# Loading half an expert weight tile by rows instead of by columns, in a one-core hybrid layer with a mixture of experts

## The chip, the core and the metric

The kernel runs on one core of a Trainium2 chip. The metric is the device time of one execution in microseconds. TensorE (PE) does the matrix products, VectorE (DVE) and ScalarE (ACT) the elementwise work, GpSimd (POOL) a little; SyncE (SP) issues nearly all DMA transfers, which 16 DMA engines carry out.

## The reference

One layer on 256 tokens of width 1024 in float32: an SSD branch and a "fox" attention branch from one large projection, merged and added to the stream; a cross attention to a memory of 256 rows; then a mixture of 32 experts, each token going to 4:

```
h = h + merged @ w_out
h = h + memory_cross_attention(rms_norm(h), rms_norm(mem), w_cross_q, w_cross_kv, w_cross_o)
h = h + moe_ffn(rms_norm(h), w_router, b_router, w_expert_in, b_expert_in, w_expert_out, b_expert_out)
return rms_norm(h, norm_final_g)

def expert_block(xb, e):
    hgl = xb @ w1[e] + b1[e]                     # w1[e]: 1024 x 2048
    glu, lin = minimum(hgl[:, :1024], 7), clip(hgl[:, 1024:], -7, 7)
    return (glu * sigmoid(1.702 * glu) * (lin + 1)) @ w2[e] + b2[e]     # w2[e]: 1024 x 1024
```

All weights of all 32 experts have to come from HBM: 32 times 12 MB, some 402 MB of the 471 MB that the kernel moves.

## The kernel before, in words

The program has two parts.

The first part is a list of 256-column weight units (`units`): each is a 1024x256 block of a weight matrix, 1 MB. SP loads unit u into one of two raw buffers (`load(u)`, L330 to L333; the wait at L332 holds it until DVE is done with unit u-2, by `w_lo_ready`), as 1024 runs of 1 KB. ACT makes the rounded part `w_hi` (L999), DVE the rest `w_lo` (L1284), and PE multiplies with both (`project`, L549 to L568, 48 matmuls a unit). The last units are called out 0 to 3, ck 1 to 3 (keys of the cross attention), cq 0 to 3 (queries), cv 0 to 3 (values) and co 0 to 3 (its output).

The second part is the loop over experts ("items"). An expert's weights come as 6 chunks of 2 MB; `e_chunk` (L312) views a chunk as 128 rows of 4096 floats (16 KB), each row for one partition. Ten slots in SBUF hold chunks; a slot is two neighbouring pages of 2048 floats in each of the 128 partitions (`e_slot`, L318, `PAGE` = 2048). PE uses the chunks in order; when it has used one it adds to `e_used`, and SP issues the `refill` of that slot (L390 to L394), a whole chunk by one transfer over 128 partitions.

The first ten chunks are loaded during the end of the first part, as their pages come free. They are loaded in halves, by `piece(n, h)` (L335 to L338): slot n, half h, 1 MB, 20 pieces in all. Both halves add 16 to the same semaphore `e_loaded[n]`, and PE waits until it shows 32, so only the slot as a whole is waited for. The order is written out in SP's program and everything in it goes into one queue:

- one piece behind each of the loads of out 3, ck 1, ck 2, ck 3, cq 0, cq 1, cq 2 and cq 3 (slots 0, 1, 2 and 6; `ahead`, L358 to L364);
- one piece ahead of and one behind the load of cv 2 (slot 4), the first after PE has finished cq 3;
- one behind the load of co 2 and one behind that of co 3 (slot 3); the load of co 2 first waits for the cross attention's last product (`xo_psum`);
- then both pieces of slot 7, and after DVE's last `w_lo` both of slot 8;
- after PE's last projection both of slots 5 and 9;
- then the two small loads `b2` (L387, 32 partitions) and `gfin` (L400), and then the refills.

Of the kernel before, what the change touches and what calls it, by code (L numbers as in the profile page):

```python
# [32 lines left out]
CHUNKS = 6  # L33
# [12 lines left out]
def layer_program(nc, x, mem, norm_mix_g, w_in, conv_w, conv_b, dt_bias, a_log, d_skip, ssd_norm_g,  # L46
# [52 lines left out]
    with ExitStack() as ctx:  # L99
# [3 lines left out]
        def sem(name):  # L103
            return ctx.enter_context(nc.semaphore(name))


        PAGE = 2048
# [3 lines left out]
        def page(n, count=PAGE, at=0):  # L111
            return arena[:, n * PAGE + at:n * PAGE + at + count]
# [185 lines left out]
        e_loaded = [sem(f"e_loaded{s}") for s in range(SLOTS_W)]  # L298
# [13 lines left out]
        def e_chunk(expert, s):  # L312

            if s < 4:
                return w_ein[0, expert, 256 * s:256 * (s + 1), :].rearrange("(p c) n -> p (c n)", c=2)
            return w_eout[0, expert, 512 * (s - 4):512 * (s - 3), :].rearrange("(p c) n -> p (c n)", c=4)

        def e_slot(b):  # L318

            return page(W_AT[b], 2 * PAGE)  # L320
# [5 lines left out]
        def _(sp_):  # L326
            for half in range(2):
                cols = slice(512 * half, 512 * (half + 1))
# [5 lines left out]

            def piece(n, h):  # L335

                cols = slice(PAGE * h, PAGE * (h + 1))
                sp_.dma_start(e_slot(n)[:, cols], e_chunk(n // CHUNKS, n % CHUNKS)[:, cols]).then_inc(e_loaded[n], 16)  # L338

            load(0)  # L340
            load(1)
# [9 lines left out]
            for u in range(2, unit("out", 3)):  # L351
                load(u)
                if u < 6:
                    rows = slice(32 * (u - 2), 32 * (u - 1))
# [4 lines left out]
            for u in range(unit("out", 3), unit("cv", 1)):  # L359
                load(u)  # L360
                if ahead:
                    if ahead[0] == (6, 0):
                        sp_.wait_ge(a_lo_ready, SPLIT["u2"] + 4)
                    piece(*ahead.pop(0))  # L364
            load(unit("cv", 1))
            sp_.wait_ge(w_done, 2 * unit("cq", 3) + 2)
            piece(4, 0)
            load(unit("cv", 2))
            piece(4, 1)
            for u in range(unit("cv", 3), unit("co", 2)):  # L370
                load(u)
# [45 lines left out]
            for tb in range(TB):  # L417
                for half in range(2):
                    cols = slice(512 * half, 512 * (half + 1))
# [1254 lines left out]
```

## Time and profile before

| what | us |
|---|---|
| three runs | 1382.94, 1383.07, 1380.01 |
| median | 1382.94 |
| the profiled execution, its own time | 1382.94 |
| its span | 1381.1 |
| PE busy | 1315.6 |
| the cross attention with its projections, from PE's start on out 0 to the first item | 311.5 to 462.7 |
| items | 462.7 to 1381 |

The profile cuts the span into 40 slices and gives for each how busy an engine was, in tenths, and what the DMA engines moved. PE is at nine tenths nearly everywhere. The DMA engines are half busy in the first part and full from the 16th slice on, at about 428 GB/s. A chain of waits, followed back from the end, shows which of the two held the other up.

### The profile page before, as it was taken

The numbers are of one execution on the slowest core, as the hardware profiler recorded it, in microseconds if no ns is written. First come the engines' busy times: TensorE is split into PE (matmuls) and PEld (weight loads), VectorE is DVE, ScalarE is ACT, GpSimd is POOL, SyncE is SP. The second block draws the span as 40 slices with busy tenths as digits, with TensorE's granted clock in tenths as the row PEclk, the third lists the DMA queues.
The fourth block names the chain that finished last, engine by engine and source line by source line (L and its number), as shares of the span: only waits on it lengthen the run. The fifth ranks groups of instructions, "written<-read, shape, count | busy, mean of one in ns | idle before, by whom it ended". The sixth has DMA issues, their size and how long they took to land.

```text
span 1381.1 us, 18128 instructions
## 1 busy us (share of the span) xinstructions
PE 1315.6 (95%) x7448; PEld 730.7 (53%) x7448; DVE 427.4 (31%) x810; ACT 364.4 (26%) x558; POOL 34.6 (3%) x57
## 2 busy tenths in 40 slices
PE   6999999999999999999999989999899998899997
PEld 6999999999999433333333333333333333333332
DVE  5775657576553311211121112111112111121111
ACT  5854446644443211111111111111111111111111
POOL 2001200001001000000000000000000000000000
PEclk8999999999999999999999999999999999999999
DMA  7545443359747799999999999999999999999995
GB/s 234 158 152 152 138 139 122 123 183 322 272 169 291 284 403 428 428 428 429 427 430 428 428 429 428 429 428 427 428 429 427 431 426 428 430 426 432 426 431 222
DMA packets 97515, 471.01 MB, mean 341 GB/s; under 512 B 8332, under 2 KB 69912, under 8 KB 71608
## 3 DMA queue, kind: packets, MB, share of 16 engines
q1 hardware_dynamic: 97232, 470.19, 84.5%
q8 instruction: 40, 0.66, 0.2%
q10 hardware_dynamic: 232, 0.07, 0.0%
q14 instruction: 11, 0.09, 0.0%
HBM read 469.19 MB, written 1.05 MB: 340 GB/s over the span
## 4 chain that ended last, share of the span: by engine, by line
PE 69%; DMA 28%; ACT 1%; DVE 1%; issue 0%; ACTq 0%; DVEq 0%; SPq 0%
DMA arena<-in_w_expert_in 28%; PE ps L909 17%; PE ps L936 11%; PE ps L566 7%; PE ps L567 7%; PE ps L568 7%; PE ps L861 3%; PE ps L877 3%; PE ps L557 1%; PE ps L559 1%; PE ps L558 1%; PE ps L869 1%; PE ps L885 1%; PE ps L922 1%; PE ps L918 1%; PE ps L770 1%
## 5 line engine op out<-in xcount | busy, mean ns | idle before, releaser
L909 PE MATMUL ps<-arena 128*64 128x512 f32 x2048 | 456.5, 598 | 43.8 <-DMA arena<-in_w_expert_in 43.3
L909 PEld LDWEIGHTS ps<-arena 128*64 128x64 f32 x2048 | 144.4, 137 | 350.2 <-issue 263.4
L1633 DVE TENSOR_SCALAR arena<-ps 128x512 f32<-128x512 f32 x32 | 22.1, 692 | 686.0 <-PE ps L909 686.0
L936 PE MATMUL ps<-arena 128*64 128x512 f32 x1024 | 226.8, 595 | 0.0
L566 PE MATMUL ps<-A_hi,w_hi 128*128 128x256 f32 x576 | 168.1, 292 | 5.6 <-DVE A_lo L1251 4.3
L567 PE MATMUL ps<-A_lo,w_hi 128*128 128x256 f32 x576 | 165.0, 286 | 0.0
L568 PE MATMUL ps<-A_hi,w_lo 128*128 128x256 f32 x576 | 164.9, 286 | 0.0
L1284 DVE TENSOR_TENSOR w_lo<-w_raw,w_hi 128x1024 fp32r<-128x1024 f32 x120 | 142.7, 1231 | 58.6 <-ACT w_hi L999 58.2
L936 PEld LDWEIGHTS ps<-arena 128*64 128x64 f32 x1024 | 70.7, 137 | 135.7 <-issue 135.7
L1215 ACT ACTIVATE arena<-arena 128x512 f32<-128x512 f32 x32 | 20.1, 630 | 462.9 <-DVE arena L1633 462.9
L999 ACT ACTIVATE w_hi<-w_raw 128x1024 fp32r<-128x1024 f32 x120 | 119.9, 1047 | 25.1 <-DMA w_raw<-in_w_out 7.2
L566 PEld LDWEIGHTS ps<-A_hi,w_hi 128*128 128x128 f32 x576 | 112.6, 195 | 8.1 <-issue 6.8
L567 PEld LDWEIGHTS ps<-A_lo,w_hi 128*128 128x128 f32 x576 | 112.8, 196 | 0.1
L568 PEld LDWEIGHTS ps<-A_hi,w_lo 128*128 128x128 f32 x576 | 112.6, 195 | 0.0
L1222 ACT ACTIVATE arena<-ps 128x512 f32<-128x512 f32 x32 | 19.1, 597 | 243.8 <-PE ps L936 243.8
L877 PE MATMUL ps<-arena 64*128 64x512 f32 x264 | 65.6, 615 | 0.7 <-ACT arena L1222 0.7
L861 PE MATMUL ps<-arena 128*64 128x512 f32 x264 | 63.9, 605 | 0.2 <-DVE arena L1601 0.2
L1609 DVE TENSOR_TENSOR arena<-ps,prm 128x512 f32<-128x512 f32 x33 | 22.8, 692 | 75.2 <-PE ps L869 75.2
L877 PEld LDWEIGHTS ps<-arena 64*128 64x128 f32 x264 | 22.7, 186 | 43.1 <-issue 41.5
L1208 ACT ACTIVATE arena<-ps 128x512 f32<-128x512 f32 x33 | 19.7, 597 | 82.5 <-PE ps L861 82.5
L1215 ACT ACT_TABLE_LOAD x32 | 41.1, 1283 | 0.9 <-issue 0.3
L861 PEld LDWEIGHTS ps<-arena 128*64 128x64 f32 x264 | 16.0, 136 | 43.5 <-issue 43.1
(305 smaller groups left out, 1344.0 us busy)
## 6 DMA issues: line engine op xcount, KB each, us to landing
arena<-in_w_expert_in SPq DMA_DIRECT2D x120, 2048.0 KB, 39.5
arena<-in_w_expert_out SPq DMA_DIRECT2D x62, 2048.0 KB, 42.9
w_raw<-in_w_in SPq DMA_DIRECT2D x32, 1024.0 KB, 5.4
arena<-in_w_expert_in SPq DMA_DIRECT2D x16, 1024.0 KB, 9.8
w_raw<-in_w_cross_kv SPq DMA_DIRECT2D x8, 1024.0 KB, 7.4
w_raw<-in_w_ssd_branch SPq DMA_DIRECT2D x4, 1024.0 KB, 5.3
w_raw<-in_w_fox_branch SPq DMA_DIRECT2D x4, 1024.0 KB, 5.4
w_raw<-in_w_out SPq DMA_DIRECT2D x4, 1024.0 KB, 5.3
```

The source lines that it names most:

```text
L566: mm(o, w_hi[:, s, k, :], a_hi[:, k, :], start=(k == 0), stop=False)
L567: mm(o, w_hi[:, s, k, :], a_lo[:, k, :], start=False, stop=False)
L568: last = mm(o, w_lo[:, s, k, :], a_hi[:, k, :], start=False, stop=(k == KT - 1))
L861: last = mm(ps[64 * half:64 * (half + 1), 2, :], sel[:, 64 * tb:64 * (tb + 1)], xtok[:, tb, 512 * half:512 * (half + 1)], start=(tb == 0), ...
L877: last = mm(ps[:, 4 + 2 * tb + half, :], sgT[rows, tb * P:(tb + 1) * P], ys[rows, :], start=False, stop=bool(each), skip_group_check=True)
L909: last = mm(ps[64 * half:64 * (half + 1), b, :], xg_cols[:, 2 * (s % 2) + c, s // 2, :], w[:, at:at + 512], start=False, stop=(s == 3 and ...
L936: last = mm(ps[64 * half:64 * (half + 1), 3, :], at_cols[:, c, s - 4, :], w[:, at:at + 512], start=(s == 4 and c == 0), stop=(s == 5 and c ...
L999: A(w_hi[:, p % 4, :, :], raw_w[u % 2][:, :, j * P:(j + 1) * P], ACT.Copy).then_inc(w_hi_ready, 1)
L1215: A(sig, glu, ACT.Sigmoid, scale=ALPHA).then_inc(sig_ready, 1)
L1284: V_.tensor_tensor(w_lo[:, p % 4, :, :], raw_w[u % 2][:, :, j * P:(j + 1) * P], w_hi[:, p % 4, :, :].bitcast(f32), ALU.subtract).then_inc( ...
L1609: V_.tensor_tensor(xgT.rearrange("p (m a j) -> p m a j", m=4, a=2), ps[:, 2, :].rearrange("p (m a j) -> p m a j", m=4, a=2), prm[:, 136:14 ...
L1633: V_.tensor_scalar(glu, ps[:, 0, :], LIMIT, None, ALU.min).then_inc(glu_ready, 1)
```

## The change

`piece` splits a slot's tile by partitions (rows) and no longer by columns. Before, half h was the columns 2048h to 2048h+2047 in all 128 partitions: 128 runs of 8 KB. Now half h is the whole 16-KB row in the 64 partitions 64h to 64h+63: 64 runs of 16 KB. The number of pieces, their bytes, their order, their waits and their semaphores stay. Each piece now writes into both pages of its slot.

```diff
             def piece(n, h):
 
-                cols = slice(PAGE * h, PAGE * (h + 1))
-                sp_.dma_start(e_slot(n)[:, cols], e_chunk(n // CHUNKS, n % CHUNKS)[:, cols]).then_inc(e_loaded[n], 16)
+                rows = slice(64 * h, 64 * (h + 1))
+                sp_.dma_start(e_slot(n)[rows, :], e_chunk(n // CHUNKS, n % CHUNKS)[rows, :]).then_inc(e_loaded[n], 16)
```

On SP, behind the loads of out 0 to 3 (`w_raw<-in_w_out`), the instructions now stand like this (`arena` is the memory that holds the slots, 128x2048 or 64x4096 the partitions and floats in each):

```order
 L333 DMA w_raw<-in_w_out 128x8x256 x4
-L338 DMA arena<-in_w_expert_in 128x2048
+L338 DMA arena<-in_w_expert_in 64x4096
 L333 DMA w_raw<-in_w_cross_kv 128x8x256
-L338 DMA arena<-in_w_expert_in 128x2048
+L338 DMA arena<-in_w_expert_in 64x4096
 L333 DMA w_raw<-in_w_cross_kv 128x8x256
```

Loads and pieces alternate as they did; only the shape of a piece is another. The end of the preload, on SP too, from the load of co 3 (`w_raw<-in_w_cross_o`) to the two small loads:

```order
 L333 DMA w_raw<-in_w_cross_o 128x8x256
-L338 DMA arena<-in_w_expert_in 128x2048 x5
-L338 DMA arena<-in_w_expert_out 128x2048 x2
-L338 DMA arena<-in_w_expert_in 128x2048 x2
+L338 DMA arena<-in_w_expert_in 64x4096 x5
+L338 DMA arena<-in_w_expert_out 64x4096 x2
+L338 DMA arena<-in_w_expert_in 64x4096 x2
 L387 DMA arena<-in_b_expert_out 32x1024
```

Nine pieces stand in a row there, before and now. Nothing moves on the other engines.

## Rows read from the trace of the kernel before

**Rows 1.** The page, the span in 40 slices: PE busy in tenths; DMA GB/s.
```profile
PE   6999999999999999999999989999899998899997
...
GB/s 234 158 152 152 138 139 122 123 183 322 272 169 291 284 403 428 428 428 429 427 430 428 428 429 428 429 428 427 428 429 427 431 426 428 430 426 432 426 431 222
```

**Rows 2.** Busy time by stage: stretch, its us, each engine, clock, DMA share, GB/s.
```profile
311.50:462.70 151.20, 149.62 (x1148) 140.82 (x1146) 77.97 (x132) 63.69 (x92) 9.85 (x8) 1.00 0.73 262
...
353.60:376.80 23.20, 23.20 (x195) 23.20 (x194) 10.14 (x9) 9.26 (x11) 0.00 (x0) 1.00 0.81 274
...
500.00:755.00 255.00, 255.00 (x1192) 92.02 (x1190) 43.98 (x100) 37.63 (x58) 0.00 (x0) 1.00 1.01 428
755.00:1381.00 626.00, 575.55 (x2622) 200.02 (x2618) 94.54 (x212) 87.59 (x135) 0.00 (x0) 0.99 0.98 417
```

**Rows 3.** PE's waits from 311 us on: total us, times, longest.
```profile
PE ps L909 <- DMA arena<-in_w_expert_in: 43.3, 36, 2.6
PE ps L770 <- issue: 0.8, 1, 0.8
```

**Rows 4.** The chain that ended last, in order of time: start, us, what.
```profile
482.45 7.02 PE ps L936 x32
...
758.88 36.72 DMA arena<-in_w_expert_in
```

**Rows 5.** SP's timeline, 317 to 470 us: start, us, line, transfer, count.
```profile
320.44 0.37 SPq L333 DMA_DIRECT2D w_raw<-in_w_cross_kv  x1
...
363.51 6.13 SPq L333 DMA_DIRECT2D w_raw<-in_w_cross_kv  x2
...
416.40 0.37 SPq L333 DMA_DIRECT2D w_raw<-in_w_cross_o  x1
...
443.23 0.81 SPq L338 DMA_DIRECT2D arena<-in_w_expert_out  x2
...
466.54 3.74 SPq L394 DMA_DIRECT2D arena<-in_w_expert_out  x2
```

**Rows 6.** DMA issues at 320:322, 331:334, 363:365 us: KB, us to landing.
```profile
w_raw<-in_w_cross_kv SPq DMA_DIRECT2D x1, 1024.0 KB, 7.7
...
w_raw<-in_w_cross_kv SPq DMA_DIRECT2D x1, 1024.0 KB, 8.3
...
w_raw<-in_w_cross_kv SPq DMA_DIRECT2D x1, 1024.0 KB, 7.4
```

**Rows 7.** DMA in a load (324.5:326.5), then in pieces (448:454).
```profile
DMA packets 689, 0.70 MB, mean 352 GB/s; under 512 B 1, under 2 KB 689, under 8 KB 689
...
DMA packets 341, 2.53 MB, mean 422 GB/s; under 512 B 33, under 2 KB 33, under 8 KB 33
```

**Rows 8.** DMA in 33:37, 0.1 us a slice; the small transfer issued at 30 us.
```profile
DMA  9999999999998991603000000000000000000000
GB/s 389 369 399 389 389 379 389 389 410 379 399 359 277 215 205 21 103 0 62 0 0 0 0 0 0 0 0 0 0 0 0 0 0 0 0 0 0 0 0 0
...
b1raw<-in_b_expert_in SPq DMA_DIRECT2D x1, 128.0 KB, 5.7
```

**Rows 9.** Timelines: DVE, PE on cv 0; ACT, DVE, PE on co 3.
```profile
372.64 2.36 DVE L1284 TENSOR_TENSOR w_lo<-w_raw,w_hi 128x1024 fp32r<-128x1024 f32 x2 [3.40 <-ACT w_hi L999]
...
378.16 0.47 PE L557 MATMUL ps<-w_hi,B_hi 128*128 128x256 f32 x1
...
427.65 2.01 ACT L999 ACTIVATE w_hi<-w_raw 128x1024 fp32r<-128x1024 f32 x2 [3.42 <-DMA w_raw<-in_w_cross_o]
...
428.74 2.36 DVE L1284 TENSOR_TENSOR w_lo<-w_raw,w_hi 128x1024 fp32r<-128x1024 f32 x2
...
437.21 0.36 PE L566 MATMUL ps<-A_hi,w_hi 128*128 128x256 f32 x1
```

**Rows 10.** DMA GB/s around the first refills: 457:480, 0.575 us a slice; 465:500, 0.875 us.
```profile
GB/s 0 0 0 114 235 278 370 107 36 0 0 0 0 0 28 0 0 0 399 57 199 370 427 456 427 399 456 427 456 427 456 370 456 427 399 427 399 456 456 456
...
GB/s 19 0 150 150 262 412 431 431 412 449 393 487 412 468 393 449 431 412 431 412 487 412 412 449 431 393 375 449 356 468 431 337 19 281 187 412 356 468 412 468
```

## The prediction

> **What bounds the kernel now.** I read the page's slices first. PE shows nine tenths nearly everywhere, so it looks like the bound; but DMA climbs to 428 GB/s in the 16th slice and stays there [rows 1]. The table by stage tells the stages apart [rows 2]. From 311.5 to 462.7 us, the stretch in which the pieces are loaded, PE is busy for 149.6 of 151.2 us and DMA moves 262 GB/s: PE sets the time. From 500 to 755 us both are full, and from 755 us on PE idles for 50 of 626 us while DMA stays at 417. PE's waits say for what: 43.3 us in 36 waits, all for expert weights, and otherwise nothing over 0.8 us after 311 us [rows 3]. The chain has its first long stretch in a weight transfer at 758.9 us [rows 4]. So from there the end hangs on the stream of refills, and that stream has no gap since about 494 us [rows 10]. When it ends is settled by when it starts; and the first refill waits for PE's first item (issued at 466.5 us, [rows 5]). Two things can therefore make the kernel slower by way of the pieces: the first item starts later, or the pieces are still in the queue when the first refill comes.
>
> **What the change touches.** 20 transfers of 1 MB (1.0486e6 bytes), same order, same queue. Removed: 128 packets of 8 KB each; added: 64 packets of 16 KB. SP's instructions stay as many, so issuing costs nothing more (0.6 us a piece, hidden in SP's waits). The whole question is how long one piece holds the DMA engines.
>
> **Price of a piece.** Before: pieces alone run at 422 GB/s, so 1.0486/0.422 = 2.49 us [rows 7]. A load (1-KB runs) runs at 352 GB/s, 2.98 us. The trace of before has no piece over 64 partitions. Nearest below: packets of 16 KB over 128 partitions, the refills, run at 428 [rows 1, 2], which is 2.45 us. Nearest above: the small `b1raw` transfer, 128 KB into 32 partitions. In tenths of a microsecond from 33 us [rows 8], the load ahead of it goes at 389 GB/s with the engines full; where the small one takes over (14th and 15th slice, engines still at nine tenths) the same full engines move only 215 and 205. That isn't the slow start of a queue that was idle, since they were running. All engines were at work, so what was short is the way into those few partitions. At 205 GB/s a piece takes 5.1 us, at half of 422 it takes 4.97. I take 4.97: 2.48 more than before. Ends kept for the range: 2.45 and 5.1 us.
>
> The Trainium skill has this as a rule (SBUF — State Buffer, section "Door 1: The DMA port swizzle"): the partition number picks one of 16 ports, partitions 0 to 63 reach 8 of them and so do 64 to 127, and transfers of 1 MiB were measured at 196 GB/s into 64 partitions and 328 into 128. By that rule, the halving in rows 8 is no accident of a small transfer; its figures make 5.35 against 3.20 us, 2.15 more a piece, and as an estimate from that page the sum below would be 18 x 0.33 = 6 us smaller, some 10 us in place of 16.
>
> **Step 1, the first item starts later.** In this stretch one load and one piece alternate in one queue, and PE wants one unit each 5.8 us (23.2 us for four cq units, [rows 2]). Before, a pair costs the DMA engines 2.98 + 2.49 = 5.47 us: just under, so PE never waited. Now it costs 2.98 + 4.97 = 7.95 us, and DMA sets the pace. SP doesn't hold it back: a load is issued when `w_lo` of the unit two earlier is done, 3.5 us after that unit landed, so the next is in the queue before the one ahead has landed. Counted through:
> - ck 1 landed at 320.44 + 7.7 = 328.1 us [rows 5, 6], behind one piece; now 328.1 + 2.5 = 330.6.
> - Up to cv 0 follow 7 pieces and 7 loads: 7 x 7.95 = 55.7, so cv 0 lands at 386.3. Before: 363.51 + 7.4 = 370.9 [rows 5, 6].
> - From landing to the whole of `w_lo`: 3.45 us (427.65 to 431.10 for co 3, [rows 9]). So PE can start cv 0 at 389.7.
> - PE started it at 378.16 [rows 9], where `w_lo` had been ready since 375.0. 3.2 us of the lateness are swallowed by this lead, the rest stays: 389.7 - 378.2 = **11.5 us**.
>
> Behind it, cv 1 has no piece ahead of it (lands 3 us later, needed 8 us later), the pieces of slot 4 have PE's softmax gaps, and co 3 lands 2.5 us later relative to PE: the first half of its `w_lo` was ready at 430.0 and PE came to it at 437.2 [rows 9]. No more is lost there. From cv 0 to the first item everything moves by 11.5 us as a block. PE's clock was at 1.00 of full speed in this stretch [rows 2]; I count nothing for it, as waits of up to 2.6 us [rows 3] left it at 0.99 in the stage of the items [rows 2].
>
> **Step 2, the pieces reach into the refills.** From the load of co 2 on (issued at 416.40; data follows an issue by 0.9 us, as with the first refill: 466.54 and 467.4, [rows 5, 10]) the queue holds co 2, a piece, co 3, nine pieces more: 2 x 2.98 + 10 x 4.97 = 55.7 us. It isn't interrupted: the last four are issued at 443.2 + 11.5 = 454.7, when their predecessors still run. Start 417.3 + 11.5 = 428.8, end 484.5; `b2` (0.13 MB into 32 partitions at 211 GB/s) and `gfin` (0.52 MB at 400) add some 1.9 us: 486.4. The data of the first refill began at 467.4 (slices of 457:480, [rows 10]), now due at 478.9. The stream is 7.5 us late on top. It gets part of this back: at its start it ran at 399, 57, 199, 370 instead of 428 (0.575-us slices: 0.9 us), and around 493 us it had a hole of 337, 19, 281, 187 (0.875-us slices: 1.8 us); both gaps close when work is queued. Left: 7.5 - 2.7 = **4.8 us**. Items 0 and 1 don't wait: slot 5 lands at 474.6 and is used in item 0's last stretch, which begins at 482.45 + 11.5 = 494; slot 9 lands at 484.5 and is item 1's fourth chunk, that item beginning at 482.45 + 7.02 + 11.5 = 501 [rows 4].
>
> **Sum.** 11.5 + 4.8 = 16.3 us. From 755 us on the stream binds, so it arrives at the end undiminished. The profiled execution took 1382.9 us (span 1381.1), which is also the median of the runs: 1382.9 + 16.3 = **1399.2 us**. Each 0.1 us on a piece is worth 1.8 us (8 pieces in step 1, 10 in step 2): at 5.1 us 1401.5; at 4.6 us, if engines drift apart enough to share better, 1392.5.
>
> **Rivals.**
> 1. *Width doesn't matter, the time stays* (the other side). A piece of 16-KB packets takes 2.45 to 2.49 us whatever its partitions; a pair stays at 5.5 us, under PE's 5.8, and nothing changes: 1382.9 us, at best 0.7 less (18 x 0.04). For it: 128 KB is a small sample, and only two slices show the low rate. Against: those two, with full engines. It decides below 5.8 - 2.98 = 2.8 us a piece; up to there PE hides all. Chance 0.10.
> 2. *A narrow piece uses only eight engines, and the next piece the other eight.* Then each engine has 2 x 2.98 + 4.97 = 10.9 us of work in two units against PE's 11.6; loads land up to 2.5 us later, inside a lead like the 3.2 us of step 1: 1383 to 1387 us. Against: in rows 8 a transfer over 32 partitions kept all engines at nine tenths. Chance 0.06. The Trainium skill (DMA: Bandwidth & Descriptors, "Why a DMA increments its semaphore by 16 and not by 1") has the number of engines as the largest up to 16 that divides the outermost dimension of both sides; 64 gives 16, which is against this rival.
> 3. *It is worse than half.* Single engines already lag in this stage (one load behind a piece landed after 8.3 us instead of 7.4, [rows 6]), and two engines at one door may lose more. At 5.8 us a piece, with 0.83 x 18 = 15 us more: 1414 us. Nothing but such lags speaks for it. Chance 0.06.
>
> **How the numbers follow.** Forecast 0.78, its own range 1391 to 1411 (4.5 to 5.6 us a piece). About 0.3% (4.1 us) is what a measurement of this kernel can tell from no change. Rival 1 is "same" but for 0.02 faster, rival 2 half same and half slower; the rest is slower: faster 0.02, same 0.12, slower 0.86. The range goes from 1386, which takes in half of rival 2, to 1412; rival 1 and most of rival 3 are left out.
>
> **What would show it.** The rate in the stretch of slots 5 and 9 alone: 210 GB/s and not 422, with the engines at nine tenths. Loads behind a piece landing after 12 us in place of 7.4. PE waiting on `w_lo` some 2 us in each unit from ck 3 or cq 0 to cv 0, ten or so in all, and none before. First item near 474. No hole in DMA from the load of co 2 to the end. Slower with pieces still at 420 GB/s would prove me wrong throughout; pieces at 210 with PE starting its items on time would break step 1; an item start 11 later and an end just 11 later, step 2.

## The result, and the profile after

The changed kernel took 1417.58 us (median of its runs, 1416.70 to 1417.95) against 1381.59 us for the kernel before (1380.01 to 1383.07): a ratio of 1.0260, with a 95% interval of 1.0242 to 1.0277. It is slower, as forecast, but by 36.0 us where 16.3 were forecast, and outside the range. The profiled execution took 1416.29 us, its span is 1414.5 us; before 1382.94 and 1381.1. The profiled executions lie 33.4 us apart and the medians 36.0, as that of before was 1.3 us above its median and that of the changed kernel 1.3 us below; what follows accounts for the 33.4.

The span of the changed kernel in 40 slices, as in [rows 1] (a slice is now 35.4 us wide):

```profile
PE   7999999998699999999999999999988999989997
...
GB/s 229 162 141 149 153 117 132 154 165 241 218 198 160 217 374 429 428 427 429 427 429 429 429 428 428 429 428 427 428 428 428 429 427 429 429 428 429 428 429 231
```

The 10th to 14th slices together move less (241, 218, 198, 160, 217; before 322, 272, 169, 291, 284), and one slice of PE falls to six tenths. From the 16th slice on nothing has changed: DMA is full at 428. So the loss lies ahead of the items, and the full part starts later. Busy time by stage (columns as in [rows 2]):

```profile
311.50:462.70 151.20, 131.79 (x962) 128.36 (x961) 67.91 (x85) 53.49 (x77) 5.17 (x4) 0.93 0.87 203
...
375.00:385.00 10.00, 7.24 (x48) 7.27 (x48) 2.36 (x2) 2.49 (x3) 0.00 (x0) 0.83 1.06 215
385.00:395.00 10.00, 7.71 (x50) 7.33 (x49) 2.36 (x2) 2.49 (x3) 0.00 (x0) 0.83 1.06 197
```

In the stretch of 151.2 us in which PE had been busy for 149.6, it is busy for 131.8. From 375 to 395 us the DMA engines are busy all the time (1.06) and move only 215 and 197 GB/s, and the clock granted to PE is 0.83 on the mean. What PE waits for is told by its list of waits from 311 to 492 us (columns as in [rows 3]):

```profile
PE ps L566 <- DVE w_lo L1284: 12.1, 5, 3.3
PE ps L533 <- DVE st L1245: 3.8, 1, 3.8
PE ps L566 <- issue: 2.7, 1, 2.7
PE ps L770 <- issue: 0.8, 1, 0.8
```

Before, nothing but the last of these was there. Five times PE waits for `w_lo`, up to 3.3 us each. DVE in its turn waits for ScalarE and ScalarE for the load (cq 3's rows stand further below), so it is the load that is late. The chain of waits, followed back from the end, goes through exactly these loads and not through PE (start, us, what):

```profile
320.00 12.61 DMA w_raw<-in_w_cross_kv
...
336.11 18.33 DMA w_raw<-in_w_cross_kv
...
357.94 17.34 DMA w_raw<-in_w_cross_q
...
378.78 16.96 DMA w_raw<-in_w_cross_q
...
491.61 13.96 PE ps L909 x64
...
734.65 35.87 DMA arena<-in_w_expert_in
```

A load behind a piece takes 12.6 us from issue to landing at first, 15.4 next and 16.9 to 18.6 from then on, up to cq 3; before it was 7.4 to 8.3 [rows 6]. The first item starts at 491.6 us instead of 462.7, which is 28.9 us late. To the end of the span it is then 922.9 us, before 918.4: 4.5 us more. 28.9 + 4.5 = 33.4 us, the growth of the span.

### The profile page after: what moved, and what is told of

Its sections match the earlier page's. It is cut to its first block, busy times and chain, and to the rows that moved or that the text cites. A ratio compares the mean times of both kernels' runs of the same rounds, so it can differ in the third digit from the quotient of the medians.

```text
span 1414.5 us, 18128 instructions
## 1 busy us (share of the span) xinstructions
PE 1327.4 (94%) x7448; PEld 739.6 (52%) x7448; DVE 427.7 (30%) x810; ACT 364.4 (26%) x558; POOL 34.1 (2%) x57
## 4 chain that ended last, share of the span: by engine, by line
PE 62%; DMA 34%; DVE 1%; ACT 1%; issue 0%; ACTq 0%; DVEq 0%; SPq 0%
DMA arena<-in_w_expert_in 30%; PE ps L909 15%; PE ps L936 10%; PE ps L566 6%; PE ps L567 6%; PE ps L568 6%; PE ps L861 3%; PE ps L877 3%; DMA w_raw<-in_w_cross_q 2%; DMA w_raw<-in_w_cross_kv 2%; PE ps L557 1%; PE ps L559 1%; PE ps L558 1%; DVE w_lo L1284 1%; PE ps L869 1%; PE ps L885 1%
## 5 line engine op out<-in xcount | busy, mean ns | idle before, releaser
L909 PEld LDWEIGHTS ps<-arena 128*64 128x64 f32 x2048 | 143.9, 137 | 355.3 <-issue 261.3
L936 PEld LDWEIGHTS ps<-arena 128*64 128x64 f32 x1024 | 70.7, 137 | 135.7 <-issue 135.7
L999 ACT ACTIVATE w_hi<-w_raw 128x1024 fp32r<-128x1024 f32 x120 | 119.8, 1047 | 76.5 <-DMA w_raw<-in_w_cross_q 28.6
L1222 ACT ACTIVATE arena<-ps 128x512 f32<-128x512 f32 x32 | 19.1, 597 | 243.7 <-PE ps L936 243.7
L566 PE MATMUL ps<-C_hi,w_hi 128*128 128x256 f32 x128 | 39.2, 306 | 11.4 <-DVE w_lo L1284 8.7
L566 PE MATMUL ps<-B_hi,w_hi 128*128 128x256 f32 x128 | 38.1, 298 | 3.4 <-DVE w_lo L1284 3.4
```

The source lines that it names most:

```text
L566: mm(o, w_hi[:, s, k, :], a_hi[:, k, :], start=(k == 0), stop=False)
L909: last = mm(ps[64 * half:64 * (half + 1), b, :], xg_cols[:, 2 * (s % 2) + c, s // 2, :], w[:, at:at + 512], start=False, stop=(s == 3 and ...
L936: last = mm(ps[64 * half:64 * (half + 1), 3, :], at_cols[:, c, s - 4, :], w[:, at:at + 512], start=(s == 4 and c == 0), stop=(s == 5 and c ...
L999: A(w_hi[:, p % 4, :, :], raw_w[u % 2][:, :, j * P:(j + 1) * P], ACT.Copy).then_inc(w_hi_ready, 1)
```

## The experiments

The question was first whether 64 neighbouring partitions cost what the forecast said, and then why the alternation of loads and pieces costs so much more than their sum.

### 1. The transfers alone

A kernel that only moves data, with SP alone at work:

```diff
+group(*[lambda u=u: load(u) for u in range(8)])      # eight 1 MB loads in 1-KB runs
+group(*pieces_alone(wide))                           # eight column halves, 8-KB runs
+group(*pieces_alone(narrow))                         # eight row halves, 64 neighbouring partitions
+group(*pieces_alone(even))                           # eight halves of every second partition
+group(*between(wide))                                # a load, a column half, a load, ...
+group(*between(narrow))                              # a load, a row half, a load, ...
+...                                                  # three more mixtures
```

> This kernel leaves the whole layer out: SyncE alone issues groups of weight transfers into SBUF and waits for each group, so each form is measured by itself (1 MB each unless said). A = a transfer into 64 neighbouring partitions has half the way in; B = it is the 16-KB packets or the contiguous megabyte in HBM that costs. Alone, from issue to landing: a column half some 4.5 us; a row half 7 us by A and by B; a half of every second partition (same 16-KB packets, all over the width) 4.5 by A and 7 by B. Chains of 8 without a wait: 8 column halves 22 us; 8 row halves 42 us by both; 8 even/odd halves 22 by A, 42 by B. Chains of 8 loads (1-KB runs) alternating with 8 pieces: column halves 46 us; row halves 64 us if a pair costs 2.98 + 4.97 us as I predicted, 75 to 80 us if mixing the two is what my prediction missed (the full kernel showed some 9.5 to 10.5 us a pair). Row halves cut into 8-KB packets: as the row halves by A, 46 us by B. Two loads, then both row halves: 64 us if only the sum of work counts, less if the halves of different partitions overlap.

DMA traffic in the stretch of each of the six chains, in that order:

```profile
DMA packets 8319, 8.39 MB, mean 335 GB/s; under 512 B 128, under 2 KB 8319, under 8 KB 8319
...
DMA packets 1152, 8.39 MB, mean 399 GB/s; under 512 B 128, under 2 KB 128, under 8 KB 128
...
DMA packets 639, 8.37 MB, mean 211 GB/s; under 512 B 128, under 2 KB 128, under 8 KB 128
...
DMA packets 639, 8.39 MB, mean 405 GB/s; under 512 B 127, under 2 KB 127, under 8 KB 127
...
DMA packets 9472, 16.78 MB, mean 370 GB/s; under 512 B 256, under 2 KB 8448, under 8 KB 8448
...
DMA packets 8961, 16.79 MB, mean 224 GB/s; under 512 B 256, under 2 KB 8448, under 8 KB 8448
```

The chains took 25.1, 21.0, 39.8, 20.7, 45.4 and 75.0 us. Eight row halves in 39.8 us are 4.97 us each, the forecast's price to the hundredth. The engines were not idle meanwhile (the time that their packets took, as a share of 16 engines' span, in the third chain):

```profile
q1 hardware_dynamic: 639, 8.37, 99.3%
```

The fourth chain has the same packets and also only 64 partitions per transfer, but every second one: 405 GB/s. So it is neither the size of the packet nor the number of partitions, it is which partitions. (Row halves cut into 8-KB packets, behind loads, stayed slow too: 78.6 us for eight pairs.) The last row holds the surprise. The parts add to 25.1 + 39.8 = 64.9 us, the mixed chain took 75.0: 9.4 us a pair and not 8.1. With column halves the mixed chain (45.4) costs what its parts do (46.1).

### 2. and 3. Half of the change each

```diff
-rows = slice(64 * h, 64 * (h + 1))
+rows, cols = ((slice(64 * h, 64 * (h + 1)), slice(0, 2 * PAGE)) if n in (0, 1, 2, 6)     # 3: n not in
+              else (slice(0, P), slice(PAGE * h, PAGE * (h + 1))))
```

The second experiment has only the eight pieces between the loads as row halves (step 1), the third only the other twelve (step 2).

> Only the 8 pieces that alternate with loads (slots 0, 1, 2, 6) go by rows, the other 12 by columns as before. If the 36 us came mostly from the stage where load and piece alternate: 1381.6 + 28 to 31 = some 1411 us, first item 27 to 29 us later. By my prediction's own sum it would be 11.5 us: 1393. If the rest of the pieces matters as much: under 1400.

> The complement: the 8 alternating pieces by columns, the other 12 (slots 4, 3, 7, 8, 5, 9) by rows. First item within 1 us of before, pieces reach into the refills: +4.8 us by my step 2, 1386.4 us (4 to 8). If step 2 is hidden: 1381.6. If the costs of the two steps aren't separate: more than 8 us.

Step 1 alone: 1412.63 us against 1382.28, ratio 1.0221 (1.0196 to 1.0247). Step 2 alone: 1386.12 us, ratio 1.0036 (1.0021 to 1.0050). The first item in the chain of each, the second experiment's first:

```profile
491.89 13.95 PE ps L910 x64
```

```profile
459.27 13.95 PE ps L910 x64
```

The eight pieces alone make the whole lateness of the first item (491.9, with the full change 491.6), worth 30.4 us of the time. With the twelve, the item starts at 459.3, even 3.4 us earlier than in the profiled run of before, and the span ends at 1382.4, 923.1 us later: 4.7 more than before's 918.4. Their own effect is there, 4.7 us from the item on, and of it 3.8 us show in the time. That 4.7 is no scatter: in the profiled runs of experiments 2, 4, 7 and 9, whose last pieces aren't narrow, the same stretch takes 918.0 to 918.7 us.

### 4. Every second partition

```diff
-rows = slice(64 * h, 64 * (h + 1))
+rows = slice(h, P, 2)
```

> All 20 pieces are half the partitions again and 16-KB packets again, but every second partition (even ones, then odd ones) instead of a block of 64. By A (the width of partitions reached is what counts) pieces run at 400 GB/s or more and the time is that of before, 1381 to 1385 us. By B (the packets or the HBM side) it is that of the change, some 1417 us.

1381.48 us against 1382.28, ratio 0.9995 (0.9985 to 1.0004), and the loads land 6.4 to 8.2 us after their issue, as before. Twenty pieces of 64 partitions with 16-KB packets cost nothing if the 64 are spread. This holds the size of the packet, the count of partitions, the double use of pages and the order fixed, so what makes the loss is the neighbourhood of the partitions. One thing more differs: a row half reads 1 MB of HBM in one stretch, this form every second row of 2 MB. But a refill reads 2 MB in one stretch too, and refills run at 428 GB/s.

### 5. What in the mixture costs more than its parts

```diff
+chain(load_in, halves_in_turn)       # loads as in 1 (rows of w_in, 32 KB apart)
+chain(load_kv, halves_in_turn)       # loads of w_cross_kv, rows 8 KB apart
+chain(load_in, always_low)           # every row half into partitions 0 to 63
+chain(load_big, halves_in_turn)      # a column half in place of a load
+...                                  # eight loads of w_cross_kv alone
+paced(halves_in_turn)                # loads of w_cross_kv, each held until the one two earlier has landed
+...                                  # the same with column halves, with every second partition
```

> The whole layer is left out again; SyncE alone issues chains of 8 pairs, a load of 1 MB and a row half of 1 MB. The first such chain took 75.0 us where its parts alone take 25.1 + 39.8 = 64.8. Theory 1: a row half in flight also slows the load packets of engines that have gone ahead, so the loss comes with every mix and stays near 10 us a chain, whatever the source of the load (32-KB or 8-KB row pitch) and whichever half is taken; with column halves in the place of the loads (8-KB packets, 21.0 us alone) 70 us in place of 60.8. Theory 2: the pitch of the source in HBM costs, then the chain with the cross attention's matrix takes 80 us or more and the other 75. Theory 3: switching between the two halves costs, then always the lower half gives 65. Paced chains, where a load is issued only when the load two before has landed, as the full kernel does: if the pacing is what made 10.5 us a pair out of 9.4, 8 pairs take 84 us by rows; if not, 75. Column and even/odd halves: 45 us either way.

The five took 77.0, 67.9, 72.7, 64.8 and 75.5 us (parts: 64.9; with column halves in place of the loads 60.8). So the excess is not bound to the change of halves (72.7 with one half only), is present with 8-KB packets too, though smaller (4.0 us), and differs with the matrix that the loads read: 10 to 12 us with `w_in` in the first two such chains, 3 with `w_cross_kv`, although eight loads of `w_cross_kv` alone took the same 25.1 us. The paced chain reads `w_cross_kv` too and has an excess of 10.6; whether by its pace or by chance, experiment 10 asks. Paced chains with column halves or with every second partition took 45.0 and 44.7 us.

### 6. and 7. Two loads, then two pieces

```diff
-if ahead:
+if ahead and (u - unit("out", 3)) % 2 == 1:
 ...
-    piece(*ahead.pop(0))
+    for _ in range(2):
+        piece(*ahead.pop(0))
```

The sixth experiment is the changed kernel with this order, the seventh the kernel before with it.

> The change with one edit in the order: the 8 alternating pieces are issued two by two behind every second load (load, load, row half, row half), so fewer changes between the two kinds. In the DMA-only runs this order took 66.1 us for 8 pairs against 75.0. If the mixing of loads and row halves is what I had left out: the sum of the prediction holds again, 1382.3 + 11.5 + 4.8 = 1399 us, within 4. If the cost isn't in the mixing: near 1417.

> The same order, two pieces behind every second load, with the pieces by columns as before: what the order alone costs. Two pieces hold the queue for 5 us, and a load behind them lands some 2.5 us later than before, inside the lead of 3.2 us: 1382 to 1384 us. If the lead is too small, up to 1388.

Alone on the chip, two loads and then two row halves had cost 66.1 us for eight pairs, nearly the sum of parts. In the kernel this order gave 1411.31 us (ratio to before 1.0209, 1.0188 to 1.0231), some 6 us less than the changed kernel and not the 18 that I had expected. The kernel before doesn't care (1381.62 us, ratio 0.9995, 0.9984 to 1.0006). PE's waits of the sixth, from 311 to 492 us:

```profile
PE ps L567 <- DVE w_lo L1285: 8.2, 2, 7.8
PE ps L558 <- DVE w_lo L1285: 6.2, 1, 6.2
```

They are fewer and longer; two narrow pieces in a row now stand ahead of every second load. The order in the queue is worth 6 of the 18 us, and the expectation of 1399 missed. (In the chain alone 11% of the loads' packets ran while a 16-KB packet of a row half was in flight; in this kernel, from 333 to 396 us, it was 64%. How the two kinds meet isn't settled by the order in the queue.)

### 8. A narrow stream beside wide ones

Does a transfer into a narrow place slow the packets of others that go elsewhere? Beside eight column halves, and beside eight loads, nine small transfers of 32 KB run from ScalarE's queue into four partitions, either neighbouring or four apart:

```diff
+rows = slice(0, 4) if n % 2 == 0 else slice(0, 16, 4)
+act.dma_start(arena[rows, PAGE * (16 + j):PAGE * (17 + j)], chunk(20 + j)[rows, 0:PAGE]).then_inc(side, 16)
```

> The whole layer is left out. SyncE streams 8 column halves (then, in the second part, 8 loads with 1-KB runs) over 128 partitions; beside it ScalarE's queue sends 9 small transfers of 32 KB into 4 partitions, once into partitions 0 to 3 (one narrow place), once into 0, 4, 8, 12 (spread). Each uses 4 engines with one 8-KB packet per transfer, so the engines' work is the same in both. Theory local: only what goes to the same place is slowed; while the side stream runs, the 12 other engines keep 0.31 us a packet, some 350 GB/s altogether in the narrow case and 420 in the spread. Theory spill: transfers waiting for the narrow place hold up packets for other places as well; the whole stream drops towards 220 GB/s in the narrow case, and stays at 420 in the spread.

DMA traffic in a stretch of the loads: alone, beside the stream into four neighbouring partitions, beside the one into four spread ones:

```profile
DMA packets 5181, 5.22 MB, mean 348 GB/s; under 512 B 79, under 2 KB 5181, under 8 KB 5181
...
DMA packets 1145, 1.28 MB, mean 160 GB/s; under 512 B 41, under 2 KB 1124, under 8 KB 1124
...
DMA packets 1620, 1.81 MB, mean 362 GB/s; under 512 B 49, under 2 KB 1592, under 8 KB 1592
```

Together they move 160 GB/s where 348 went before. Of 1145 packets only 21 are of 8 KB, the small stream's, 0.17 of the 1.28 MB: it takes few bytes, and yet the others wait. Nearly all of them do: the middle one of the loads' 1-KB packets takes 51 ns alone, 48 beside the spread stream and 108 beside the narrow one, where all but the fastest twentieth take 58 or more. Over whole chains: column halves 21.0 us alone, 31.2 beside the narrow stream, 23.8 beside the spread one; loads 25.0, 34.4 and 27.0. So a crowded place slows packets for other places too.

That is what the sum of parts leaves out, and the packet records of the kernel's own trace show it at work. From 332.6 to 395.8 us a 1-KB packet of a load takes 84 ns on the mean while a 16-KB packet of a row half is in flight, and 51 without one. In experiment 4, with every second partition, the same two means are 50.1 and 49.7 ns (320 to 371 us). The row halves' own packets stay at 1.24 us in the kernel, 1.23 in the chain alone. Beside each other it is the load that gets dearer, not the row half.

### 9. One slot only

```diff
-if n in (0, 1, 2, 6)
+if n == 6
```

> Only slot 6's two pieces, behind the loads of cq 2 and cq 3, go by rows; the other 18 by columns. By the prediction's sum cv 0 lands 2 x 2.48 = 5 us later, of which a lead of 3.2 us and the slack of a pair (5.8 - 5.47) take most: +1 to +2 us, 1383 to 1384.5. If each row half beside loads costs 1.3 to 2.5 us more than the sum says: +4 to +6 us, 1386 to 1388.

1383.80 us against 1382.71, ratio 1.0018 (1.0000 to 1.0035); PE waits twice, 0.9 and 0.8 us:

```profile
PE ps L567 <- DVE w_lo L1285: 0.9, 1, 0.9
PE ps L558 <- DVE w_lo L1285: 0.8, 1, 0.8
```

The median, 1.1 us above that of before, fits the forecast's sum for two pieces. But three of the twelve runs took 1390.2 to 1390.9 us, some 8 us more, where none of the 17 of before was over 1383.44. So even two pieces can cost more than the dearer expectation; why they do so in some runs only is open; the profiled execution, at 1385.10, is none of the three.

### 10. to 12. What lifts the kernel's pair to 10.5 us

From 332.6 us, where ck 1 lands, to 395.8, where cq 3 lands, are six pairs: 10.5 us each. The mixed chains alone took 8.5 to 9.6. Three experiments looked for the rest. The tenth repeats paced and unpaced chains three times each:

```diff
+for n in range(3):
+    chain(load_in, halves_in_turn)
+    paced(load_in, 2 * n)
+    chain(load_kv, halves_in_turn)
+    paced(load_kv, 2 * n + 1)
+    chain(load_cq, halves_in_turn)
```

> The layer is left out. The chains of 8 pairs (load, row half) again, three times each in turn, to see whether source or pace makes the differences: unpaced with the first projection's matrix (75.0 and 77.0 us so far), paced with the same, unpaced with the cross attention's matrix (67.9), paced with the same (75.5), unpaced with half of the loads from the query matrix. If pacing costs by itself, each paced chain lies 5 us or more above its unpaced partner. If it is the source, the unpaced ones differ steadily by 7 to 9 us. If it is chance how the engines drift apart, the repeats of one kind scatter as much as the kinds differ.

Loads of `w_in`: unpaced 82.5, 74.0, 78.6 us, paced 77.8, 84.2, 71.6. Loads of `w_cross_kv`: unpaced 66.2, 66.5, 69.2, paced 67.3, 66.8, 65.4. The kernel's own sources mixed: 70.4, 72.6, 75.1. Pacing shows no cost of its own; chains with loads of `w_in` lie higher, and the same chain scatters by up to 13 us. The paced chain with `w_cross_kv` that took 75.5 us in experiment 5 didn't come again.

The eleventh takes the sources of the kernel's own stretch and adds ScalarE's three copies between a landing and the next issue:

```diff
+chain(load_like, halves_in_turn)     # at once
+paced(2 * n)                         # held by the landing two earlier
+paced(2 * n + 1)                     # held by the landing and three 128x1024 copies
```

> No layer is computed; the kernel only moves weights: eight loads with the matrices of the kernel's own stretch (one block of w_out, three of w_cross_kv, four of w_cross_q), a row half behind each, in one queue, first all issued at once, then with each load held until the one two earlier has landed, then with each load held until ScalarE has made three 128x1024 copies (3 us or more) of the load two earlier, as the kernel's rounding does. The three chains are run three times. The sum of parts is 64.8 us; the kernel took 10.5 us a pair, which would be 84 us for eight. If the kernel's slow pairs come from the delay between a landing and the next issue (the queue runs short of work), the third kind takes 80 to 86 us and the second some 70. If the delay does no harm, since another load and piece still lie in the queue, all three kinds lie at 66 to 76 us and the rest of the kernel's 10.5 us a pair has another cause, such as the traffic of the computing engines.

At once 73.4, 80.4, 68.8 us; held by the landing 70.1, 71.8, 67.3; with the copies 75.6, 74.1, 69.1. The means are 74.2, 69.7 and 72.9 us, which differ by less than the repeats of one kind do. The delay makes the chain no slower than issuing at once, and all three kinds are far from the 84 of the kernel's pace.

The twelfth lets the computing engines work beside the same chain:

```diff
+if n % 4 in (1, 3):   # 110 copies of 128x512 on ScalarE, 110 sums on VectorE
+if n % 4 in (2, 3):   # 170 float32 matmuls on TensorE
```

> No layer is computed. The chain of the kernel's own stretch (a block of w_out, three of w_cross_kv, four of w_cross_q, a row half behind each, all in one queue) runs twelve times: alone; with ScalarE and VectorE making 110 copies and sums of 128x512 each beside it; with TensorE making 170 float32 matmuls beside it; with all three; and that three times over. Alone it took 73.4, 80.4 and 68.8 us in the experiment before; the kernel's pace of 10.5 us a pair would be 84 us. If the SBUF traffic of the computing engines is what makes the kernel's pairs slow, the chains beside them take 80 to 88 us in all three rounds. If it does nothing, all twelve lie at 67 to 80 us with no order in them, and what lifts the kernel's pairs over 9 us stays open.

Alone 68.7, 67.4, 79.0 us; beside ScalarE and VectorE 69.8, 84.2, 69.8; beside TensorE 78.2, 77.0, 78.3; beside all three 79.6, 70.9, 76.5. The slowest and the fastest of the twelve, in the trace:

```profile
DMA packets 8962, 16.79 MB, mean 199 GB/s; under 512 B 256, under 2 KB 8448, under 8 KB 8448
...
DMA packets 8961, 16.79 MB, mean 249 GB/s; under 512 B 256, under 2 KB 8448, under 8 KB 8448
```

The same chain moves anything from 199 to 249 GB/s. The nine with engines beside them have a mean of 76.0 us; the nine without, of this experiment, of the eleventh at once and of the tenth's own mixture, 72.9. Three microseconds at such a scatter show a tendency and no cause. So alone on the chip a pair takes 8.2 to 10.5 us, the kernel's 10.5 lies at the upper end of it, and it stays near there: the second experiment's first item came at 491.9 us, and the changed kernel's five runs agree within 1.7 us.

What differs between a fast and a slow chain can be read from the packet records. In the fastest of these twelve 17% of the loads' 1-KB packets ran while a row half's packet was in flight, and they took 59 ns on the mean; in the slowest it was 68% and 79 ns. In the kernel, over its six pairs, it was 91% and 81 ns. With 64 of the 1024 packets for each of 16 engines, 81 ns make a load of 5.2 us; with 4.96 us for the row half (4 packets of 1.24 us for each engine) that is 10.2 of the 10.5 us a pair. Why the two kinds meet so steadily in the kernel, and only at times in the chains, isn't settled.

## Why the prediction was wrong, step by step

**What bounds the kernel: right.** The item start and the stream of refills decide. In the profile after, the end is the item start plus 922.9 us, and the chain goes back from refills to the first item and from there to loads.

**Price of a piece: right.** 4.97 us forecast, 4.97 measured (39.8 us for eight), by half the partitions at half the rate; that it fits to the hundredth is luck, as a column half in such a chain took 21.0 / 8 = 2.63 us where 2.49 was reckoned. The stretch of the last pieces in the kernel after (462 to 478 us):

```profile
DMA packets 277, 3.51 MB, mean 220 GB/s; under 512 B 62, under 2 KB 62, under 8 KB 62
```

220 GB/s, where it was 422 [rows 7] and 210 was forecast. The estimate from the page's figures, 5.35 against 3.20 us, would have taken the change's cost to 10 us, further off; its difference of 2.15 us a piece agrees with single transfers (7.2 against 5.1 us from issue to landing in experiment 1), where those in a row differ by 2.35. By Door 1 of the Trainium skill's page SBUF — State Buffer, 64 neighbouring partitions reach half of the ports; the 211 against 399 GB/s of experiment 1 agree. The same page says in "Can I just issue two DMAs to hit both halves?" that "The only way to hit all 16 ports is one transfer spanning all 128 partitions"; if that means 128 filled partitions, the transfers into every second one, 64 partitions at 405 GB/s, disagree, and the measurement decides.

**Step 1, +11.5 us forecast, +28.9 measured: this step failed.** Its frame held. DMA sets the pace, the loads from ck 3 on are late, PE waits for `w_lo`, and behind cq 3 everything moves as a block. Its term "7 x 7.95 = 55.7" did not. It added the time of a load to the time of a row half, as if each packet took the time it takes alone. Of its two parts the 4.97 for the row half held (4.96 by the kernel's packets), and the 2.98 for the load didn't: beside row halves a load costs some 5.2 us. The landings say what that makes:

- ck 1 was forecast to land at 330.6 and landed at 320.00 + 12.6 = 332.6 us, 2.0 later.
- The seven pairs to cv 0 took 69.9 us (332.6 to 388.49 + 14.0 = 402.5), so 10.0 us each and not 7.95: 14.2 us more. This is the mis-sized term, by the slowing of the loads' packets that experiment 8 and the kernel's trace show. Some 1.2 us of the 2.0 a pair come in chains without any computing too (9.1 us, the mean of the kernel's mixture in experiments 10 to 12); that the kernel has more goes with more of its load packets running beside row halves, and why they do is open.
- 11.5 + 2.0 + 14.2 = 27.7 of the 28.9 us. The other 1.2 us are PE's own.

Those 1.2 us come from the clock, for which I had counted nothing. ScalarE, VectorE and PE on cq 3 in the kernel after (start, us, instruction, idle time before it):

```profile
395.76 2.00 ACT L999 ACTIVATE w_hi<-w_raw 128x1024 fp32r<-128x1024 f32 x2 [8.25 <-DMA w_raw<-in_w_cross_q]
...
396.85 2.36 DVE L1284 TENSOR_TENSOR w_lo<-w_raw,w_hi 128x1024 fp32r<-128x1024 f32 x2 [8.38 <-ACT w_hi L999]
...
398.22 0.36 PE L566 MATMUL ps<-C_hi,w_hi 128*128 128x256 f32 x1 [3.26 <-DVE w_lo L1284]
398.41 0.28 PE L567 MATMUL ps<-C_lo,w_hi 128*128 128x256 f32 x1
398.53 0.28 PE L568 MATMUL ps<-C_hi,w_lo 128*128 128x256 f32 x1
...
400.01 0.41 PE L567 MATMUL ps<-C_lo,w_hi 128*128 128x256 f32 x1
400.22 0.41 PE L568 MATMUL ps<-C_hi,w_lo 128*128 128x256 f32 x1
...
407.09 0.47 PE L557 MATMUL ps<-w_hi,B_hi 128*128 128x256 f32 x1
```

PE waits 3.3 us, then its matmuls follow each other every 0.12 us, soon every 0.21 us, and from 402.3 us on every 0.12 again. The table for two stretches of this one unit has the clock in the third column from the end, 0.50 and then 1.00:

```profile
399.00:402.00 3.00, 3.00 (x16) 3.00 (x16) 0.21 (x1) 0.00 (x0) 0.00 (x0) 0.50 0.48 132
402.50:405.50 3.00, 3.00 (x27) 3.00 (x26) 1.94 (x2) 1.98 (x2) 0.00 (x0) 1.00 0.51 179
```

The granted clock is at the lower level (1.2 GHz) for some 3 us in this unit, with a wait of 3.3 us ahead of it, and the stages from 375 to 395 us show the same mean of 0.83 above. cq 3 therefore takes 7.5 us instead of 5.8. PE comes to cv 0 at 407.1 us, 28.9 us after 378.16 [rows 9], while its `w_lo` is done at 405.9. The two ways to cv 0, by its own landing and by PE's slow cq 3, are 1.2 us apart, and the slower one counts. My reason, that waits of up to 2.6 us had left the clock at 0.99 [rows 2, 3], was read from another stage, where there are fewer waits in the same time.

**Step 2, +4.8 us forecast, +4.5 measured: right.** The third experiment alone gives +4.7 from the first item on. In this stretch nearly only row halves stand in the queue, and there adding up single prices comes within 0.3 us. The DMA traffic from 485 to 540 us of the kernel after, 1.375 us a slice:

```profile
GB/s 191 250 238 191 215 238 203 191 215 262 203 140 218 331 444 453 405 429 429 453 405 429 429 441 417 429 429 429 417 417 441 429 417 417 453 429 417 405 465 429
```

The first refill is issued at 495.5 us; the rate stays near 210 until about 503, the end of the pieces and small loads, and the stream behind has no hole like that of 493 us of before, as forecast.

**The rivals.** The first (width doesn't matter) and the second (eight engines) fell with experiment 1: single pieces at 211 GB/s with all engines at work. The third, "worse than half", named 5.8 us a piece and 1414 us. Its time came near by luck, as its figure for the piece didn't hold: a piece takes 4.97. But it asked the right question, what two engines do to each other at one place, and asked it of pieces only; the loads between them paid. Had it been applied to the pair, 9.4 us would have made it 1.4 x 7 = 10 us more in step 1.

**What would show it.** PE's waits on `w_lo` were to be 2 us a unit and ten in all; those put down to `w_lo` come to 12.1 us, and all four rows above to 19.4, of which 0.8 was there before. Loads were to land after 12 us; only the first did (12.6).

## What to carry to other kernels

When a tile has to be cut in two transfers, keep all 128 partitions in each, or take every second one; a block of 64 neighbouring ones halves the rate. Prices of transfers may be added only while they don't meet: a transfer that crowds a few partitions also slows everything queued beside it, so bound a mixture from above by more than its sum. And where a bound moves from PE to loads, PE's waits come with it, and here the lower clock came with them; it belongs in the sum where PE's own chain is close to the loads'.

## What the hardware showed that I had not expected

- Every second partition of 64: 405 GB/s; 64 neighbouring ones: 211; all 128: 399 (eight transfers of 1 MB each in a row).
- While transfers of 32 KB into four neighbouring partitions run, they and the loads beside them move 160 GB/s together, where the loads alone moved 348; four spread partitions leave 362. The Trainium skill (DMA: Bandwidth & Descriptors, "Back-pressure in remote DMA") tells of transfers between the SBUFs of two cores that a saturated destination port clogs the path for engines that share it. Here loads from HBM are slowed in a like way; that it is by the same cause isn't shown.
- Eight pairs with loads of `w_in` (rows 32 KB apart) took 71.6 to 84.2 us, with loads of `w_cross_kv` (rows 8 KB apart) 65.4 to 69.2 but for one chain of 75.5, though both take 25.1 us for eight when alone. The distance of the rows doesn't settle it: the kernel's own mixture, without any `w_in`, took 67.4 to 80.4. Why was not tried.
- In the stretch where PE waited 2 to 4 us before each unit (345 to 405 us), its granted clock was 0.83 on the mean, and a unit of 48 matmuls took up to 7.5 us in place of 5.8.
